# Down products of an FFN as 64-row products in the two row halves of the PE array

**Profile.** The page is one execution under the profiler, slowest core; times in us unless marked ns, Lnnn a source line. Parts: engine busy times, 40 slices in busy tenths (PEclk is TensorE's granted clock), DMA queues, the critical chain, the costliest instruction groups (busy, mean ns, idle before and its releaser), DMA issues.

```text
span 1353.3 us, 31424 instructions
## 1 busy us (share of the span) xinstructions
PE 1328.3 (98%) x12584; PEld 1288.1 (95%) x12584; DVE 855.3 (63%) x1327; ACT 692.1 (51%) x995; POOL 77.6 (6%) x113
## 2 busy tenths in 40 slices
PE   7999999999999999999999999999999999999997
PEld 7999999998888999999999999999888899999997
DVE  6656533898876756653376555349988767555533
ACT  6554423757565654443365444347466655444423
POOL 0000000200030100000010000001001310000001
PEclk9999999999999999999999999999999999999999
DMA  8544455322313644444455444443222244544541
GB/s 294 175 147 147 148 155 151 114 79 80 112 50 110 203 153 142 153 155 145 150 189 154 154 141 154 145 151 109 80 79 97 66 158 155 155 148 146 155 141 54
DMA packets 50769, 185.90 MB, mean 137 GB/s; under 512 B 5761, under 2 KB 6273, under 8 KB 50177
## 3 DMA queue, kind: packets, MB, share of 16 engines
q1 hardware_dynamic: 49104, 177.37, 41.5%
q10 hardware_dynamic: 1584, 7.35, 1.5%
HBM read 180.14 MB, written 4.56 MB: 136 GB/s over the span
## 4 chain that ended last, share of the span: by engine, by line
PE 83%; DVE 11%; ACT 3%; issue 2%; DMA 1%; POOL 0%; DVEq 0%; ACTq 0%; POOLq 0%
PE ps L479 26%; PE ps L481 25%; PE ps L480 25%; DVE wl L1592 2%; DVE ar L1749 2%; PE ps L847 1%; DVE ar L1663 1%; PE ps L749 1%; DMA raw<-wts 1%; PE ps L1035 0%; PE ps L1013 0%; DVE ar L1740 0%; ACT ar L1299 0%; ACT wh L1186 0%; PE ps L817 0%
## 5 line engine op out<-in xcount | busy, mean ns | idle before, releaser
L479 PE MATMUL ps<-xh,wh 128*128 128x320 f32 x1952 | 611.2, 313 | 8.2 <-DVE xl L1614 8.2
L1592 DVE TENSOR_TENSOR wl<-raw,wh 128x1024 fp32r<-128x1024 f32 x332 | 407.9, 1230 | 318.1 <-ACT wh L1186 317.8
L481 PE MATMUL ps<-xh,wl 128*128 128x320 f32 x1952 | 603.8, 309 | 0.0
L480 PE MATMUL ps<-xl,wh 128*128 128x320 f32 x1952 | 603.8, 309 | 0.0
L1186 ACT ACTIVATE wh<-raw 128x1024 fp32r<-128x1024 f32 x332 | 349.1, 1054 | 355.6 <-PE ps L481 339.0
L479 PEld LDWEIGHTS ps<-xh,wh 128*128 128x128 f32 x1952 | 367.0, 188 | 19.1 <-issue 9.0
L480 PEld LDWEIGHTS ps<-xl,wh 128*128 128x128 f32 x1952 | 367.2, 188 | 0.5
L481 PEld LDWEIGHTS ps<-xh,wl 128*128 128x128 f32 x1952 | 367.1, 188 | 0.0
L479 PE MATMUL ps<-hid_h,wh 128*128 (+1 forms) x704 | 217.5, 309 | 0.0
L480 PE MATMUL ps<-hid_l,wh 128*128 (+1 forms) x704 | 217.5, 309 | 0.0
L481 PE MATMUL ps<-hid_h,wl 128*128 (+1 forms) x704 | 217.5, 309 | 0.0
(11 more groups left out here) (290 smaller groups left out, 935.2 us busy)
## 6 DMA issues: line engine op xcount, KB each, us to landing
raw<-wts SPq DMA_DIRECT2D x332, 512.0 KB, 3.5
ms<-mst ACTq DMA_DIRECT2D x2, 1440.0 KB, 7.6
mout<-ms ACTq DMA_DIRECT2D x2, 1440.0 KB, 6.6
x<-xT SPq DMA_DIRECT2D x4, 320.0 KB, 4.8
yT<-x SPq DMA_DIRECT2D x4, 320.0 KB, 2.5
cs<-cst SPq DMA_DIRECT2D x1, 652.0 KB, 8.0
pr<-par ACTq DMA_DIRECT2D x1, 429.0 KB, 4.3
pr<-par ACTq DMA_DIRECT2D x1, 425.0 KB, 5.2
```

What stands on the lines that cost most here:

```text
L479: pe.matmul(out, a, rh, start=start, stop=False)
L480: pe.matmul(out, a, rl, start=False, stop=False)
L481: return pe.matmul(out, b, rh, start=False, stop=stop)
L1592: tt(wl[:, s, :], raw_of(layer, n), wh[:, s, :].bitcast(F32), ALU.subtract).then_inc(lo_ready.sem, 1)
```

**Starting point.**

- time, median of 3 runs: 1354.89 us (1354.33 to 1355.2)
- span of the profiled execution: 1353.3 us
- TensorE matmul (PE) busy: 1328.3 us (98%), 12584 instructions
- weight loads (PEld) busy: 1288.1 us (95%), 12584 instructions
- VectorE busy: 855.3 us (63%)
- ScalarE busy: 692.1 us (51%)
- PE's share of the chain that ended last: 83%
- granted TensorE clock: full level in every slice

**Computes.**

```python
def _swiglu(x, w_gate, w_up, w_down):
    return (jax.nn.silu(x @ w_gate) * (x @ w_up)) @ w_down

def _trunk_layer(x, lp, st):
    ...
    x = x + 0.5 * _swiglu(_rmsnorm(x, lp['norm_ffn1']), lp['ffn1_gate'], lp['ffn1_up'], lp['ffn1_down'])
    h = _rmsnorm(x, lp['norm_mix'])
    proj = (h @ lp['w_in']).astype(F32)
    ...
    x = x + mixed @ lp['w_out']
    x = x + 0.5 * _swiglu(_rmsnorm(x, lp['norm_ffn2']), lp['ffn2_gate'], lp['ffn2_up'], lp['ffn2_down'])
```

**Patch.** In the down stages each 128-row product becomes two 64-row products, one on partitions 0 to 63 and one on 64 to 127. Upper and lower ones alternate in the instruction stream, and the lower half works on the output tile that the upper half had two tiles before, so that the two write different PSUM banks. Both halves add into the same bank, so each waits for the other's turn on that bank: `upper_done` and `lower_done` count output tiles. The loops over k are written out as straight code. In the very last stage the last two units stay whole. To have semaphores for the two new signals, three signals of the mixer are put into one.

```diff
@@ -53,6 +53,7 @@
             + [GDN0 + 3 * GW + 128 * i for i in range(2)] + [GLA0 + 128 * i for i in range(4, 6)]
             + [RG0 + 128 * i for i in range(2, 4)])
 LATE, TURNS = 14, 6
+BEHIND = 2
 
 
 def raw_places():
@@ -110,7 +111,7 @@
 MIX_SIGNALS = {
     "padded": ("pads", "rg_pads"), "xm": 7, "lora_in": 1, "lora_mm": 3, "sg": 2, "ra": 2,
     "rw_gc": 2, "shift_kept": 1, "kkraw": 2, "kk_sq": 1, "rkr": 2, "head_sums": ("kk_sum", "rk_sum", "gdn_sum"), "cum": 2, "prev": 1,
-    "rw_P": 1, "kk_rn": 1, "rb": 1, "rw_ops": 1, "kPi": 1, "bPi": 1, "bonus": 1,
+    "rw_P": 1, "kk_rn": 1, "rb": 1, "rw_keyed": ("bPi", "rw_ops", "kPi"), "bonus": 1,
     "rw_pairs": 2, "rw_pairs_read": 6,
     "rw_rows_mm": 3, "rw_rows": 3, "conv": 6, "gdn_act": ("beta", "sp_dt", "cqk", "gsq", "cq", "gdn_ln", "gdn_rn"),
     "gates": 1, "gcum": 1, "gdn_spread": ("Gb_mm", "Gc_mm", "bb_mm"), "Gb": 2, "eG": 1,
@@ -378,6 +379,7 @@
         bank_done = signal("bank_done", 2 * (KT - 1))
         gs_ready, gu_read, sil_ready, act_ready, hh_ready, hl_ready = (
             signal(n, 2 * FT) for n in ("gs_ready", "gu_read", "sil_ready", "act_ready", "hh_ready", "hl_ready"))
+        upper_done, lower_done = signal("upper_done", 2 * FT * KT), signal("lower_done", 2 * (FT - 1) * (KT - 1))
         in_read = signal("in_read", IN_TILES)
         S = {}
         for name, n in MIX_SIGNALS.items():
@@ -571,19 +573,43 @@
                 on(pe, layer, hl_ready, f * FT + FT - 2)
                 on(pe, layer, gu_read, f * FT + FT - 1)
 
-                def down(k, i=0, start=False, stop=False):
-                    n = base + 2 * FT + k
-                    pe.wait_ge(lo_ready.sem, layer * UNITS + i * RING + n + 1)
-                    at = bass.ds(i * RING + k, 1)
-                    rh = hid_h[:, at, :].rearrange("q a t -> q (a t)")
-                    rl = hid_l[:, at, :].rearrange("q a t -> q (a t)")
-                    for m in (bank_order(layer, f) if stop else (0, 1, 4, 5, 6, 7, 2, 3)):
-                        if start and m == 2:
+                final = (layer, f) == (DEPTH - 1, 1)
+                rowed = FT - 2 if final else FT
+                items = [(0, m) for m in (0, 1, 4, 5, 6, 7, 2, 3)] + [(k, m) for k in range(1, rowed) for m in range(KT)]
+                at = {item: n for n, item in enumerate(items)}
+                told = (layer * 2 + f) * (FT - 1) * (KT - 1)
+
+                def half_down(b, k, m, j):
+
+                    (w, v), n = ((wh, hid_h), (wh, hid_l), (wl, hid_h))[j], base + 2 * FT + k
+                    return pe.matmul(ps[:, m, 0:TOK], w[half[b], slot(layer, n), m * 128:(m + 1) * 128], v[half[b], k, :],
+                                     start=b == 0 and k == 0 and j == 0, stop=b == 1 and k == FT - 1 and j == 2)
+
+                def upper(k, m, j):
+
+                    if j == 0:
+                        if at[k, m] % KT == 0:
+                            pe.wait_ge(lo_ready.sem, layer * UNITS + base + 2 * FT + k + 1)
+                            if k == FT - 2:
+                                on(pe, layer, hl_ready, (f + 1) * FT)
+                        if (k, m) == (0, 2):
                             on(pe, layer, gu_read, (f + 1) * FT)
-                        if stop and m != bank_order(layer, f)[0]:
-                            ins.then_inc(bank_done.sem, 1)
-                        ins = three(ps[:, m, 0:TOK], *wsl(slot(layer, n), m), rh, rl, start, stop)
-                    ins.then_inc(unit_used.sem, 1)
+                        if k and at[k - 1, m] % KT == KT - 1:
+                            pe.wait_ge(unit_used.sem, layer * UNITS + base + 2 * FT + k)
+                        elif k:
+                            pe.wait_ge(lower_done.sem, told + (k - 1) * (KT - 1) + at[k - 1, m] % KT + 1)
+                    ins = half_down(0, k, m, j)
+                    if j == 2:
+                        ins.then_inc(upper_done.sem, 1)
+
+                def lower(k, m, j):
+
+                    if j == 0:
+                        pe.wait_ge(upper_done.sem, (layer * 2 + f) * FT * KT + at[k, m] + 1)
+                    ins = half_down(1, k, m, j)
+                    if j == 2:
+                        last = at[k, m] % KT == KT - 1
+                        ins.then_inc((unit_used if last else bank_done if k == FT - 1 else lower_done).sem, 1)
 
                 def last_two():
 
@@ -598,18 +624,15 @@
                         if m != order[-1]:
                             ins.then_inc(bank_done.sem, 1)
 
-                down(0, start=True)
-                with pe.Fori(0, (FT - 5) // RING) as i:
-                    for k in range(1, 1 + RING):
-                        down(k, i)
-                for k in range(1 + (FT - 5) // RING * RING, FT - 2):
-                    down(k)
-                on(pe, layer, hl_ready, (f + 1) * FT)
-                if (layer, f) == (DEPTH - 1, 1):
+                for n in range(len(items) + BEHIND):
+                    for j in range(3):
+                        if n < len(items):
+                            upper(*items[n], j)
+                        if n >= BEHIND:
+                            lower(*items[n - BEHIND], j)
+                if final:
+                    on(pe, layer, hl_ready, (f + 1) * FT)
                     last_two()
-                else:
-                    down(FT - 2)
-                    down(FT - 1, stop=True)
 
             def each(fn, chunks=range(NC)):
 
```

**Estimate beforehand.** TensorE was taken to bound the kernel where the change acts, with nothing feeding it late. 21 us gained in the pairs less 3.5 us for filling and draining gave net -17 us: 1337 us, range 1328 to 1392.

**Outcome.** Run time stayed within half a per cent, up by 0.45%.

The changed kernel takes 1360.87 us (1360.35 to 1361.46, four runs) against 1354.61 us of the kernel before (1353.24 to 1355.2, four runs): 6.3 us slower, a ratio of 1.0045 with a 95% interval of 1.0032 to 1.0058. The profiled execution has a span of 1358.5 us.

What follows compares the result with a forecast made beforehand.

Steps and rivals of the forecast that it cites:

- the 13 ns per product that were to be won: Down stages: a product every 146 ns, 320 columns 133 ns, so some 13 ns per product go to something other than streaming.
- The step that failed: Down stages: a loss of 3 ns per pair, so 2,064 x 10 ns = 21 us gained, all on the path.
- older 64-row products of the mixer: Evidence that halves overlap: sixteen products with 320 columns started 55 ns apart, far under 133; reading called not safe.
- The other older products: Sixty-four 64-row products with 128 columns, alternating halves, started 54.6 ns apart: 1.3 ns over one column per cycle.
- The other difference that I had named: Caveat on the older products: their loads have 64 columns, 133 ns on record against 188.
- The halves do run at the same time: Down stages: condition for any gain, together with a loss under 13 ns per pair.
- The filling and draining of the lag: Ends of each down stage: six halves alone at each end, 0.85 us per stage, 3.5 us in all.
- The way to the other side: Down stages: lower halves wait for upper ones, 70 ns per output tile, 48 us, ending near 1390 us; slower: chance 0.4.

**Why the prediction was wrong.**

**The main cause.** I had forecast 1337 us: 21 us gained in the pairs and 3.5 us lost at the ends of the stages. The kernel took 1360.87 us against 1354.61. The change buys nothing in the middle of a stage and pays at its ends. A pair of 64-row products starts every 147 ns, exactly as a whole product did (518 pairs in a stretch of 76 us that held 520 whole products), so the 13 ns per product that were to be won are still there, in each half. And two tiles of lag leave the array half used for six products at each end of the stage. With whole products put back into the same straight code, with one signal per output tile instead of two, the kernel took 1356.5 us against 1360.9 with halves, 4.4 us; with the lag doubled to four tiles it took 1364.5 us, 3.7 us more again. The first down stage is 77.8 us long with whole products, 78.8 with a lag of two and 79.7 with a lag of four (165.66 to 245.34). The measured time lies within my range of 1328 to 1392 us only because the range reached up to a stall that did not happen.

**The step that failed.** I took a pair to lose 3 ns beside its 320 columns where a whole product loses 13 ns, 10 ns gained 2,064 times, 21 us. Measured, a pair loses 147 - 133 = 13 ns: the term is zero. With 256 columns whole products and pairs both start every 120 ns, again the columns and 13 ns. The 13 ns belong to each product in its own half, and splitting the array does not share them out.

**Why I believed it.** The 3 ns came from older 64-row products of the mixer, which started 55 ns apart and which I read at one column per cycle. Those are plain f32 and not fp32r. In the busy times of the kernel before, of those products of 320 columns alone, four are in flight from the start and the next four begin 0.27 us later (stretch, us, busy and instructions of matmuls, then of loads):

```profile
318.66:318.70 0.04, 0.04 (x4) 0.04 (x8) 1.00 0.00 0
318.70:318.80 0.10, 0.10 (x4) 0.10 (x8) 1.00 0.00 0
318.80:318.92 0.12, 0.12 (x4) 0.02 (x3) 1.00 0.00 0
318.92:318.96 0.04, 0.04 (x8) 0.03 (x4) 1.00 0.00 0
```

55 ns was an average over groups of four, not a distance in one part of the array, and 0.27 us for 320 columns is two cycles per column at 2.4 GHz: the starts in the trace are 269 ns apart in one part of the array, against 267 ns for the columns. The other older products, 54.6 ns apart with 128 columns, start in twos in the trace, 109 ns from two to two: again two cycles per column (107 ns) and 2 to 3 ns. That small loss goes with plain f32 and not with 64 rows. Whole plain f32 products of the mixer, 128 rows by 128 weight columns, in the timeline of the kernel before:

```profile
411.26 0.43 PE L1035 MATMUL ps<-ar,cs 128*128 128x320 f32 x1
411.53 0.43 PE L1035 MATMUL ps<-ar,cs 128*128 128x320 f32 x1
411.80 0.43 PE L1035 MATMUL ps<-ar,cs 128*128 128x320 f32 x1
```

They too start every 0.27 us, 269 ns in the trace. So the older products were another kind, whose loss says nothing of an fp32r one. The other difference that I had named, their loads of 64 columns, was not the reason: fp32r halves with 64 weight columns still took 147 ns per pair.

**What was right.** The halves do run at the same time: a pair takes 147 ns and a half alone takes 147 ns. The Trainium skill, in "TensorEngine Tiling (Array Packing)", section Tiling Modes, says that tiles execute independently and that a change of tiling mode drains the engine. This trace agrees with the first by those 147 ns. It fits the second: the first half after a whole product starts 0.24 us behind it, 0.09 us more than usual, and the second half 0.25 us behind the first; what the engine does in that time no row shows. The filling and draining of the lag, put at 0.85 us per stage and 3.5 us in all, measured 0.9 us per stage for two tiles; with the changes of mode the first stage grew by 1.0 us, and four such stages by about 4 us.

**The way to the other side** that I had named was a stall of some 70 ns at each tile while a lower half waits for its upper half's signal, ending near 1390 us. It did not happen: pairs follow one another every 147 ns, and with twice the lag, and so twice the time for the signals, they were no closer together. Its price was too high in one term and its distance was miscounted. I had put a whole product's 0.309 us and a load's 0.188 us one after the other, 0.497 us, before a lower half could begin. At the start of the first stage the first lower half begins at 165.25 us, 0.36 us after the upper product that it waits for (164.89), signal included. And in the order of the instructions four and a half pairs lie between the two, not three and a half, so by my own numbers some 0.6 us were there for the 0.497 us. (In the trace lower halves run ahead of that order, as this first one does, ahead of the third tile's upper product at 165.47; around 200 us the distance is 0.51 us.)

**The rest.** Of the 6.3 us some 1.7 us are not in the down stages. Whole products in straight code, with a signal per tile, took 1356.5 us (ratio to before 1.0013, 1.0004 to 1.0023) with a first down stage as long as before. The three mixer signals put into one cost nothing that can be measured (1.0002, 0.9993 to 1.0011). Straight code, the signals per tile and the layout of a new build remain, and the runs do not tell them apart. The profiled executions, one of each kernel, do not put the time in one place either. From the last product of the first down stage to the first of the second, with the first mixer in between, the kernel before took 357.1 us, the changed one 358.5 and the one with whole products in straight code 356.8; from the third to the fourth they took 356.1, 356.3 and 357.4. Within the 358.5 us of the changed kernel the granted clock fell, to 0.93 from 325 to 350 us and to 0.56 from 331 to 334 us, mostly the lower level of 1.2 GHz, where the kernel before had 1.00. What part of the median that is stays open.

**What to carry to other kernels.**

Splitting a full-height product into two row halves that run together costs the same time per pair as the whole product: the loss beside the columns comes once per product in each half, so nothing is won where the whole product already fills the rows. Whatever runs a lag behind pays the lag once per stage with half of the array idle. And a distance between starts that is read from merged records must come from products of the same kind and in the same part of the array as those that it is used for.

**What the runs showed of the hardware that was not expected.**

An fp32r product of this kernel, each with a weight load of its own, costs its columns at one per cycle of 2.4 GHz and 13 ns: 147 ns at 320 columns, 120 ns at 256. The 13 ns were the same with 128 and 64 rows, and, for halves, with 128 and 64 weight columns. A plain f32 product, also with its own load, costs two cycles per column and 2 to 3 ns: 269 ns at 320 columns, with 128 rows and with 64, and 109 ns at 128. The Trainium skill, in "TensorE: Matmul & The Clock Gate", section "Wait — 56ns, not 53.3ns?", gives about 2.5 ns beside the columns for back-to-back products at the full clock. For the fp32r products of this kernel the measurements differ, 13 ns against 2.5, and they decide; the plain f32 products, with their two cycles per column, come close to it. What the 13 ns are spent on is not settled: between the sizes run here, the number of rows, of weight columns and of token columns are ruled out as what sizes them. fp32r products that follow one another without a weight load between them were not run.
